# Two banks for the first score tiles, an earlier first mask, and the last head outputs spread over three gate units

### What does this kernel compute?

```
proj = h @ w_in                                  # split into q, k, v, g, u, z
...
scores = einsum("bhid,bhjd->bhij", qi, ki) * decay_mask
inner  = einsum("bhij,bhje->bhie", scores, vi)
cross  = einsum("bhid,bhde->bhie", qi, s) * q_decay
...
o = o * rsqrt(mean(o * o, axis=-1) + EPS)
ret_out = silu(g) * o
...
sv = einsum("gpq,bnqgc->bnpgc", gmlp_ws, zc) + gmlp_b
gm_out = u * sv
out = concatenate([ret_out, gm_out]) @ w_out
```

### What does the change do?

The scores of pairs 1 and 3 go to bank 7 instead of bank 4, and the first row sum claims bank 7 accordingly. In VectorE's program the second `gm_out` moves behind the first mask, and those after it move by one step. At the end of the twelve steps the outputs and row sums of pairs 8 to 11 stand in another order between the gate units 0, 1 and 2.

```diff
         def scores(j):
             s, h = j // 4, j % 4
-            claim(4)
+            b = sbank(j)
+            claim(b)
...
-            readers[4] = [ve.at("PT", j)]
+            readers[b] = [ve.at("PT", j)]
...
         def out_stats(j):
             if j >= 1:
                 pe.wait_ge(*ac.at("rln", j - 1))
+            else:
+                claim(7)
...
+        g_unit(0, between=8)
         out_T(9)
-        out_stats(8)
-        g_unit(0)
         out_T(10)
+        g_unit(1, between=9)
+        out_stats(10)
         out_T(11)
-        out_stats(9)
-        g_unit(1, between=10)
-        out_stats(11)
+        g_unit(2, between=11)
         readers[7] = [ac.at("rln", 11)]
-        for m in range(2, 8):
+        for m in range(3, 8):
             g_unit(m)
...
         z_stats(5)
         z_shift(4)
-        gm_out(1)
         z_shift(5)
...
-            if i < 4:
-                gm_out(2 + i)
+            if 1 <= i < 5:
+                gm_out(1 + i)
             mask(i)
+            if i == 0:
+                gm_out(1)
...
+    def sbank(j):
+
+        return 7 if j in (1, 3) else 4
```

More of the change, by code:

```diff
@@ L552, in scores @@
             for jt in range(2):
-                inst = pe.matmul(PS[4][:, jt * 256:(jt + 1) * 256], kT[:, h, s * 256 + jt * 128:s * 256 + (jt + 1) * 128],
+                inst = pe.matmul(PS[b][:, jt * 256:(jt + 1) * 256], kT[:, h, s * 256 + jt * 128:s * 256 + (jt + 1) * 128],
                                  qT[:, h, s * 256:(s + 1) * 256], start=True, stop=True)
             inst.then_inc(*mm.up("scores", j))
-            readers[4] = [ve.at("PT", j)]
+            readers[b] = [ve.at("PT", j)]
         def out_T(j):
@@ L1425, in mask @@
                 dve.wait_ge(*mm.at("o", j - 6))
-            dve.tensor_tensor(PT[:, j % 6, :, :], PS[4][:, :].rearrange("p (j n) -> p j n", j=2), Mm[:, j % 4, :, :], OP.mult
+            dve.tensor_tensor(PT[:, j % 6, :, :], PS[sbank(j)][:, :].rearrange("p (j n) -> p j n", j=2), Mm[:, j % 4, :, :], OP.mult
                               ).then_inc(*ve.up("PT", j))
```

### What did one profiled run look like?

The page is one execution under the profiler, slowest core; times in us unless marked ns, Lnnn a source line. Parts: engine busy times, 40 slices in busy tenths (PEclk is TensorE's granted clock), DMA queues, the critical chain, the costliest instruction groups (busy, mean ns, idle before and its releaser), DMA issues.

```text
span 683.0 us, 12462 instructions; the slowest of 8 cores (677.8 to 683.0 us)
## 1 busy us (share of the span) xinstructions
PE 643.1 (94%) x4367; PEld 384.4 (56%) x4367; DVE 365.2 (53%) x814; ACT 302.5 (44%) x517; POOL 44.3 (6%) x87
## 2 busy tenths in 40 slices
PE   0698999989999999999999999999999999999994
PEld 0245645446666656566565656666556565444584
DVE  0273544565484556666997125656557666411134
ACT  0845745547533478777121213111369777410111
POOL 1000000200010000000100000010000000000000
PEclk9899999999999999999999999999999999999998
DMA  8999997652679999895899999899784668550013
GB/s 225 148 163 209 220 205 125 87 115 94 118 113 167 166 173 170 147 153 110 131 169 168 171 171 171 141 162 168 119 147 77 123 107 142 97 89 1 1 47 138
DMA packets 17931, 93.03 MB, mean 136 GB/s; under 512 B 2384, under 2 KB 5840, under 8 KB 8144
## 3 DMA queue, kind: packets, MB, share of 16 engines
q0 software_dynamic: 11088, 78.78, 70.3%
q1 hardware_dynamic: 6784, 13.48, 6.2%
HBM read 165.78 MB, written 5.24 MB: 250 GB/s over the span
## 4 chain that ended last, share of the span: by engine, by line
PE 87%; DMA 7%; DVE 2%; ACT 2%; issue 2%; SPq 0%; POOL 0%; DVEq 0%; ACTq 0%; POOLq 0%
PE ps L680 53%; PE ps L359 17%; PE ps L883 12%; DMA ring<-l_w_mod 5%; DMA xT<-xin 2%; DVE gtmp L1454 1%; ACT sqo L997 1%; DVE xT L1580 0%; PE ps L439 0%; PE ps L377 0%; PE ps L809 0%; PE ps L808 0%; PE ps L523 0%; PE ps L521 0%; PE ps L805 0%
## 5 line engine op out<-in xcount | busy, mean ns | idle before, releaser
L680 PE MATMUL ps<-hT,ring 128*128 128x512 bf16 (+1 forms) x1408 | 232.8, 326 | 0.3 <-DVE wbias L1527 0.3
L680 PEld LDWEIGHTS ps<-hT,ring 128*128 128x128 bf16 x1408 | 137.4, 98 | 88.8 <-issue 0.5
L1529 DVE TENSOR_TENSOR tq<-ps,rstd 128x256 f32<-128x256 f32 (+1 forms) x160 | 87.8, 555 | 66.2 <-ACT aT L1167 39.1
L1164 ACT ACTIVATE rl<-tq,wbias 128x256 f32<-128x256 f32 (+1 forms) x128 | 76.4, 607 | 27.2 <-DVE tq L1529 26.1
L883 PE MATMUL ps<-aT,ring 128*128 128x512 bf16 (+1 forms) x512 | 83.8, 326 | 1.1 <-DVE tq L1529 1.1
L680 PE MATMUL ps<-aT,ring 128*128 128x512 bf16 (+1 forms) x512 | 84.2, 326 | 0.0
L1234 DVE SCALAR_TENSOR_TENSOR prod<-ring,scB 128x1024 bf16<-128x1024 bf16 x64 | 76.0, 1217 | 0.0
L883 PEld LDWEIGHTS ps<-aT,ring 128*128 128x128 bf16 x512 | 50.0, 98 | 34.9 <-issue 1.6
L1152 ACT ACTIVATE hT<-xT,Amod 128x256 bf16<-128x256 f32 (+1 forms) x48 | 26.8, 606 | 94.8 <-DVE xT L1492 94.8
L680 PEld LDWEIGHTS ps<-aT,ring 128*128 128x128 bf16 x512 | 49.9, 98 | 32.3
L1167 ACT ACTIVATE aT<-rl 128x768 bf16<-128x768 f32 x64 | 54.1, 845 | 5.9
(11 more groups left out here) (144 smaller groups left out, 661.7 us busy)
## 6 DMA issues: line engine op xcount, KB each, us to landing
ring<-l_ffn_w POOLq DMA_DIRECT2D x32, 1024.0 KB, 15.4
ring<-l_w_mod POOLq DMA_DIRECT2D x24, 1024.0 KB, 17.3
ring<-l_w_in POOLq DMA_DIRECT2D x14, 1024.0 KB, 20.8
xT<-xin SPq DMA_DIRECT2D x4, 768.0 KB, 10.7
xo<-xoth SPq DMA_DIRECT2D x3, 1024.0 KB, 23.3
ring<-l_w_out POOLq DMA_DIRECT2D x4, 768.0 KB, 12.8
ns<-Sfp SPq DMA_DIRECT2D x8, 256.0 KB, 2.2
ring<-l_w_out POOLq DMA_DIRECT2D x2, 1024.0 KB, 15.2
```

Of the source, the lines that this page charges most:

```text
L680: inst = pe.matmul(PS[b][:, 0:width], w[:, k, m * 128:(m + 1) * 128], rhs(k), start=(first and k == ks[0]), stop=(last and k == ks[-1]))
L1164: act.activation(rl[:, m % 2, a:b_], tq[m % 3][:, a:b_], AF.Relu, bias=wbias[2 * l][:, m, c:c + 1]).then_inc(*ac.up("relu", l, m, gi))
L1529: dve.tensor_tensor(out[:, a:b_], PS[b][:, 0:b_ - a], rstd[:, a:b_], OP.mult).then_inc(*ve.up(*sig, gi))
```

### How long did it take before?

| what | value |
|---|---|
| median of 3 runs | 682.3 us (682.1 to 683.25) |
| time of the profiled execution | 684.0 us |
| its span on the slowest core (core 5) | 683.0 us |
| TensorE busy (matmuls) | 643.1 us, 94% |
| VectorE busy, ScalarE busy | 365.2 us, 302.5 us |
| share of the chain that ended last: TensorE, DMA, VectorE, ScalarE | 87%, 7%, 2%, 2% |
| 138 to 142 us: TensorE busy, granted clock | 1.19 us, 1.00 |
| 142 to 146 us: TensorE busy, granted clock | 3.96 us, 0.57 |
| 154 to 172 us: TensorE busy, granted clock | 18.00 us, 1.00 |
| 172 to 186 us: TensorE busy, granted clock | 12.30 us, 1.00 |

### What was predicted before the run?

TensorE was taken to bound the kernel. 682.3 - 3.7 (opening) - 0.4 (tail) = 678.2 us; allowing for a later mask, 678.4 us was forecast, range 676.6 to 680.6.

### What happened to the run time?

About level: a run takes 0.48% less time than it did.

The kernel took 679.60 us (median of five runs) against 682.74 us before (five runs): a ratio of 0.9952, with a 95% interval from 0.9939 to 0.9965. By the medians that is 3.1 us less, by the interval 2.4 to 4.2 us. Single executions of a kernel fall into a slower state (one of the five before took 802.58 us), and all ratios here leave such executions out.

A forecast was written before the change was run, and what follows sets the result against it.

The forecast's parts named there:

- both gains in the sum: Opening and end of the twelve steps: 3.7 us won around the second scores, 0.4 us around pair 9's output.
- The main cause, the wait for bank 4 and the low clock after it: Second scores: bank 7 spares them the 2.85 us mask wait and the slow clock afterwards; about 4.6 us can go.
- What VectorE gives back in the opening: Opening: VectorE's remaining work makes TensorE wait some 0.35 us in step 2 and 0.6 us before the first output; 3.7 us won.
- The tail: Pair 9's output: gate unit 0 fills the 1.70 us wait, but gate unit 2 waits some 1.5 us; 0.4 us won.
- Passing on to the end: Later stages: they hold almost no idle TensorE time, so the summed gain of 3.7 and 0.4 us reaches the end.
- The way to the other side: Opening and gate unit 2: wait moves to gated-u banks with low clock, unit 2's pause draws another; 684.0 us, slower 0.03.

### Why was the prediction right?

678.4 us was forecast, 679.6 us was measured, inside the stated range of 676.6 to 680.6. The mechanism held; both gains in the sum were too large by some tenths: 3.7 + 0.4 = 4.1 us, of which 3.9 went into the forecast, where the profiles show 3.31 + 0.28 = 3.59 us. The rest of the miss is within the noise of the measured 3.1 us (2.4 to 4.2).

- **The main cause, the wait for bank 4 and the low clock after it.** All score tiles shared one PSUM bank, so the second scores waited 2.85 us for VectorE to mask the first. Giving them a second bank and changing nothing else took 682.32 us to 678.71 us (ratio 0.9943, 0.9926 to 0.9959), as much as the whole change (0.9952). The forecast took both the wait and the low clock behind it as lost time, about 4.6 us together, and that holds. With twelve matmuls on constants put into the wait, the second scores came as late as before, but the clock stayed at 1.00. The time was 680.72 us (ratio 0.9974, 0.9965 to 0.9984), and the opening (from the first scores to the row sum of pair 7) was 34.86 us long on every core, where the cores with the low clock had needed 36.26 to 36.59 us. What the forecast did not see, because its rows are those of one core, is that the same wait pulled the clock down on five of eight cores only. From the first scores to the output projection the whole change saves 1.9 to 2.1 us on the three others and 3.5 to 3.7 us on the five. The time follows the slowest core, and in the profile before that was one of the five.

- **What VectorE gives back in the opening.** The forecast was two short waits for gated-u units, 0.35 and 0.6 us; the trace has 0.38 and 0.62 us. The gain in the opening was put at 3.7 us and came out at 3.31 us (36.54 to 33.23 us, slowest core against slowest core). The difference is in how idle time was added up: the profile counts it from the modelled end of the last matmul, which lies 0.16 to 0.17 us behind the slot in which the next could have started. The old wait cost 5.18 - 2.17 = 3.01 us (the distance of the first two scores before and after), not 2.85, and the low clock 36.54 - 34.86 = 1.68 us, so the loss was 4.69 us. But each of the two new waits costs 0.17 us more too: 4.69 - (0.38 + 0.62 + 2 x 0.17) = 3.35 us.

- **The tail.** Of the 1.70 us wait before pair 9's output the forecast counted only 0.4 us as won, since pair 11's output was moved behind gate unit 1 and gate unit 2 would wait some 1.5 us for the normalised output (onorm) of pair 10. From the row sum of pair 7 to the first matmul of the output projection the trace shows 0.28 us less (29.94 to 29.66 us). Instead of one wait there are two, 0.40 us before the last row sum and 0.82 us before that onorm's bank; with 0.17 us more for each they cost 1.56 us, close to the 1.5 us of the forecast, but the first of them it did not name. The cause is the one that was named: ScalarE squares the late output of pair 11 first and only then makes the root of pair 10, and the onorm waits for that root. With these outputs, row sums and gate units reordered alone the kernel took 682.07 us, ratio 0.9995 (0.9986 to 1.0005): by itself it cannot be told from no change.

- **Passing on to the end.** The forecast let the gain pass to the end, since the later stages hold almost no idle TensorE time. From the output projection to the end of the span it is 479.7 us before and 479.6 us after, so the gain arrives whole.

- **The way to the other side.** It was that the wait moves to the gated-u banks and takes the low clock along, and that the pause in gate unit 2 draws one too, 684.0 us. Waits did move there, but as single waits of at most 0.63 us there and 1.03 us in gate unit 2 over the eight cores, and the granted clock was 1.00 on all of them from the first scores to the output projection.

The forecast reckoned only with the new order of VectorE and did not ask what the earlier mask is worth beside the second bank. The earlier mask takes from the gain: with the second bank and the old order of VectorE the opening takes 32.69 us, with the mask ahead as well 33.23 us. Once the second scores no longer need the first mask, pulling it ahead only delays the gated-u units, and TensorE waits for two of them instead of once (0.68 us) for the mask. The earlier mask alone, without the second bank, does help (679.79 us, ratio 0.9965, 0.9952 to 0.9977), so the two are remedies for the same wait. No run has the second bank with the new tail and the old order of VectorE.

The Trainium skill, page "TensorE: Matmul & The Clock Gate", section "What's actually happening", says that the array runs at half its clock when a monitor finds it idle, and that this monitor runs on its own time and not from the kernel's start. The clock of 0.50 that five of eight cores were granted around the end of the 2.85 us wait agrees with the first. That cores with the same wait of 2.84 to 2.85 us differ, some keeping the clock and others losing it at different moments, fits the second, but no run here shows the monitor's phase, so why these cores and not the others stays open.

### What carries over to other kernels?

When one PSUM bank is passed back and forth between TensorE and another engine, look at the first turns, where that engine is still busy with the stage before: a second bank for the first tiles (here two of twelve) can remove the wait without touching the other engine's order. Price an idle wait of TensorE with the clock behind it, read on several cores, since two waits of about 1 us cost less here than one of 2.85 us. And when an item is moved to fill a wait, follow what was chained behind it: the output moved behind a gate unit here brought most of the wait back, in two pieces.

### What did the runs show of the hardware?

The clock fell on some cores and not on others at the same wait. In the profiled execution of the kernel before, TensorE waited 2.84 to 2.85 us on all eight cores and the clock fell on five; with the last outputs and gate units reordered alone, and the same wait left in place, it fell on six, and not on a set that holds the five. The windows of one microsecond of the kernel before, on core 5, show when (after the engines' busy time the granted clock, the DMA share and GB/s):

```profile
141.00:142.00 1.00, 0.00 (x0) 0.00 (x0) 1.00 (x3) 0.77 (x2) 0.00 (x0) 1.00 0.13 16
142.00:143.00 1.00, 0.96 (x5) 0.53 (x6) 0.90 (x2) 0.00 (x0) 0.00 (x0) 0.71 0.87 147
143.00:144.00 1.00, 1.00 (x4) 0.39 (x3) 0.89 (x2) 0.00 (x0) 0.00 (x0) 0.50 1.39 221
144.00:145.00 1.00, 1.00 (x3) 0.30 (x2) 0.00 (x0) 0.00 (x0) 0.00 (x0) 0.50 0.76 123
145.00:146.00 1.00, 1.00 (x8) 0.64 (x7) 0.00 (x0) 0.20 (x1) 0.00 (x0) 0.59 0.97 188
```

On core 5 the granted clock is still 1.00 while TensorE is idle and falls to 0.50, the lower of its two levels (1.2 of 2.4 GHz), after work has begun again at 142.03 us; it is back at 1.00 past 146 us. On core 2 of the same execution, where the second scores start at 138.94 us, it is at 0.50 already while TensorE is idle:

```profile
138.40:138.90 0.50, 0.00 (x0) 0.00 (x0) 0.50 (x2) 0.27 (x1) 0.00 (x0) 0.50 0.75 147
```

So the fall is not tied to the end of the wait: over the eleven cores of the two executions it lies between 0.55 us before and 0.98 us after the start of the second scores. What the low clock costs is the slower work under it, and the part of it that lies in the wait costs nothing: the three cores on which the clock fell more than 0.1 us before that start have the shortest openings of the eleven, 36.26, 36.39 and 36.47 us, and the others need 36.51 to 36.59 us. On core 5 the cost shows in busy time: over the whole span the slowest core before has 643.1 us of busy TensorE, after the change 641.8 us, for the same 4367 matmuls. Single waits of 1.07, 1.60 and 1.70 us in the profiled executions lowered the clock on no core.
